# Gated DeltaNet layer on eight cores: the first transfers in another order, eight out-projections one group earlier, and two FFN tiles in the slots that they leave

## The chip, the cores and the metric

The kernel runs on all eight cores of one Trainium2 chip. Each core computes 64 of the 512 tokens and needs no result of another core. The metric is the device time of the slowest core in microseconds (us), a median of several executions.

## The reference

One layer (DEPTH is 1) on x of 512 tokens by 1024 features, float32, cut here to what matters:

```python
h = rmsnorm(x, mix_norm_w)
proj = h @ w_in                      # q, k: 8 heads of 128; v, z: 16 heads of 128; beta, a: 16 each
qkv = silu(causal_depthwise_conv(qkv, conv_w))            # 4 taps
q, k = l2norm(q), l2norm(k)          # each serves two value heads
beta = sigmoid(b);  g = -exp(a_log) * softplus(a + dt_bias)
# chunked delta rule per head: solve the unit lower triangular system L + I of each chunk,
# then S <- exp(g_last) S + k_dec^T (u - w S), o = q exp(g) S + attn (u - w S)
o = o * rsqrt(mean(o * o) + eps) * norm_w * silu(z)
x = x + o @ w_out                    # 2048 x 1024
h = rmsnorm(x, ffn_norm_w)
x = x + (silu(h @ w_gate) * (h @ w_up)) @ w_down          # hidden size 2816
return rmsnorm(x, final_norm_w)
```

## The kernel before, in words

Every core gets a window of 512 tokens that ends with its own 64. The 16 value heads are worked off in 8 groups of two heads (`delta_rule(g)`, g from 0 to 7); each group has one key head and two value heads.

**Projections.** A group needs three tiles of k and v, (g, 0), (g, 1) and (g, 2). A tile is `project_kv(g, u, k)` for k from 0 to 7, each k being three matmuls of 512 columns, because weights and inputs are split in a high and a low part. GpSimd (POOL) makes the parts `whi` and `wlo` of each half tile (a "unit" m) at lines 792 and 794, in the order of m, at most three units ahead of TensorE (PE). The tiles stream through bank 6 of PSUM (before tile (3, 0) through 6 and 7), and VectorE (DVE) empties the bank after each tile (`evac_kv`).

**The delta rule of a group.** PE does eight half levels of a triangular inverse ("half0" to "half7", lines 1085 and 1092), alternating between the two heads, and then five stages ("window0" to "window4") with the refinement, the turned values and the keys of group g + 2. Between the levels stand the hops of the state chain of group g - 1 (`HOP_AT`: "k", "z", "s", "o"), each needing ScalarE (ACT) or DVE before the next. The plan `FILL` says how many pieces of projection PE does at each step ("half", "mid", "window"); a group before the last but one has 24 pieces, and its last ones stand in the windows. Group 6 has only the 16 pieces of tiles (7, 1) and (7, 2). The last group has no tile of k or v left: its plan `FILL_LAST` gives it eight out-projections, `project_out(h)` for heads 0 to 7, one at each half. The state chain of the last group then runs by itself (the loop over t, with the out-projections that are `ahead` in between: heads 8 to 13), and heads 14 and 15 end it. All 16 heads add up in bank 6 and are added to x1 by DVE once.

**The small solve.** The diagonal 16 x 16 blocks of group g are inverted on POOL. N goes out to DRAM (`store_a(g)`, "unsolved"), comes back in blocks (`load_blocks(g)`, "blk_a"), POOL does `solve(g, part)` for four parts (lines 704, 707 and 722), and the result goes out and back (`store_solved`, `load_packed`) to be spread by DVE into `pmat`, which half0 of group g waits for. In POOL's program the parts of solve(g + 1) stand between the units of group g: parts 0 and 1 after its fourth unit, part 2 after the fifth (with `mask_rows(g + 2)` ahead of it), part 3 after the sixth; for g + 1 = 7 parts 2 and 3 both stand after unit 47, the last, and unit 47 waits until PE has used unit 44, the first half of tile (7, 1). Group 0's solve stands after unit 7, behind `mask_rows(pool, ..., 1)`, which waits for the decay rows of group 1.

**Transfers.** SyncE (SP) issues every DMA, in one order, all on one queue; a wait in that order holds back all that stands behind it. At the start: x, the first tiles, the tables, two wide tiles (q), tile 3, wide tile 2 (z, after `squares_in_bank`), tile 4, then the write of the cumulated decays and `load_rows(0)`, wide tile 3, `store_a(0)`, `load_rows(1)`, `load_blocks(0)`, wide tile 4, tile 5, wide tile 5. A wide tile, an out tile and an FFN tile have 2 MB each, a tile of k or v and a set of decay rows 0.5 MB.

**Slots at the end.** `big` 0 to 3 hold the wide tiles, then the four tiles of w_out (heads 0 to 3 in big 2, 4 to 7 in big 3, 8 to 11 in big 0, 12 to 15 in big 1), then FFN tiles. `late` 0 to 2 lie over h and the streamed weights and are free after the last unit; `last` 0 and 1 lie over the working tiles of the groups. The FFN has 11 tiles of w_gate and w_up (`gate_up(c)` uses tiles 2c and 2c + 1) and 5.5 tiles of w_down (`down(i)`); down tiles take slots as `gate_up` frees them. `big_used` counts: 2 after q, 6 after z, 7 after head 3, 8 after head 7, 9 after head 11, 10 after head 15.

## Time and profile before

| what | value |
|---|---|
| median of 3 runs | 486.24 us (484.33 to 487.73) |
| the profiled execution | 486.98 us |
| its span on the slowest core (7) | 485.2 us; all cores 477.7 to 485.2 us |
| busy on core 7 | PE 422.1 us (87%), DVE 271.0 (56%), ACT 240.3 (50%), POOL 227.8 (47%) |
| mean granted TensorE clock, core 7 | 0.974 |
| moved by DMA | 82.17 MB, mean 169 GB/s |

The profiled execution is 0.74 us above the median, and 1.8 us of it lie outside the span. Times below are microseconds from the start of the span of core 7. In this text cs is the start of the last group's own state chain (400.28 us).

### The profile page before, as it was taken

The numbers are of one execution on the slowest core, as the hardware profiler recorded it, in microseconds if no ns is written. First come the engines' busy times: TensorE is split into PE (matmuls) and PEld (weight loads), VectorE is DVE, ScalarE is ACT, GpSimd is POOL, SyncE is SP. The second block draws the span as 40 slices with busy tenths as digits, with TensorE's granted clock in tenths as the row PEclk, the third lists the DMA queues.
The fourth block names the chain that finished last, engine by engine and source line by source line (L and its number), as shares of the span: only waits on it lengthen the run. The fifth ranks groups of instructions, "written<-read, shape, count | busy, mean of one in ns | idle before, by whom it ended". The sixth has DMA issues, their size and how long they took to land.

```text
span 485.2 us, 6949 instructions; the slowest of 8 cores (477.7 to 485.2 us)
## 1 busy us (share of the span) xinstructions
PE 422.1 (87%) x2439; PEld 304.8 (63%) x2439; DVE 271.0 (56%) x560; ACT 240.3 (50%) x604; POOL 227.8 (47%) x309
## 2 busy tenths in 40 slices
PE   2899795795999899799899989989797999999996
PEld 1667453583887777688688777768685666333432
DVE  1963650863676587697758668669745654100000
ACT  4625660337746665683685676567249452121111
POOL 2442059179549839956965984995910000000000
PEclk9999998987999899999989999999989999999999
DMA  7996896660336266054234024103019969999992
GB/s 200 305 330 199 213 231 199 136 190 30 90 101 217 41 171 217 7 162 127 113 79 123 33 57 135 45 12 93 0 19 310 319 234 284 331 320 336 331 341 92
DMA packets 36083, 82.17 MB, mean 169 GB/s; under 512 B 18064, under 2 KB 27216, under 8 KB 32592
## 3 DMA queue, kind: packets, MB, share of 16 engines
q1 hardware_dynamic: 36048, 81.72, 55.5%
q8 instruction: 20, 0.33, 0.3%
q14 instruction: 15, 0.12, 0.1%
HBM read 76.70 MB, written 5.01 MB: 168 GB/s over the span
## 4 chain that ended last, share of the span: by engine, by line
PE 45%; DMA 15%; POOL 15%; DVE 14%; issue 5%; ACT 4%; SPq 1%; DVEq 0%; POOLq 0%; ACTq 0%
PE bank L843 11%; PE bank L1231 8%; DMA unsolved<-amat 5%; POOL blk_t L704 4%; PE bank L1252 4%; DMA dcmat<-decay_rows 3%; PE bank L1092 3%; DMA wraw<-in_kv_tiles 3%; DVE amat L1693 3%; PE bank L1117 3%; PE bank L893 2%; POOL blk_t L707 2%; POOL dcmat L536 2%; POOL wlo L794 2%; PE bank L1085 2%
## 5 line engine op out<-in xcount | busy, mean ns | idle before, releaser
L843 PE MATMUL bank<-h_hi,wlo 128*128 128x512 f32 x192 | 85.8, 447 | 22.0 <-POOL wlo L794 11.8
L1460 ACT CAST yr<-bank 128x256 fp32r<-128x256 f32 (+1 forms) x128 | 54.7, 479 | 81.6 <-PE bank L1092 81.5
L843 PE MATMUL bank<-h_hi,whi 128*128 128x512 f32 x192 | 78.0, 406 | 0.0
L843 PE MATMUL bank<-h_lo,whi 128*128 128x512 f32 x192 | 77.7, 404 | 0.0
L794 POOL TENSOR_TENSOR wlo<-wraw,whi 128x512 fp32r<-128x512 f32 x47 | 62.8, 1336 | 3.8
L792 POOL CAST whi<-wraw 128x512 fp32r<-128x512 f32 x47 | 37.4, 796 | 50.4 <-PE bank L843 28.6
L843 PEld LDWEIGHTS bank<-h_hi,wlo 128*128 128x128 f32 x192 | 37.6, 196 | 29.9 <-issue 20.7
L1092 PE MATMUL bank<-yr,pmat 128*128 128x256 f32 (+1 forms) x256 | 42.8, 290 | 0.5 <-ACT yr L1460 0.5
L843 PEld LDWEIGHTS bank<-h_hi,whi 128*128 128x128 f32 x192 | 37.6, 196 | 8.8
L1085 PEld LDWEIGHTS bank<-pmat,yr 128*128 128x128 f32 x192 | 28.4, 196 | 20.2 <-DVE pmat L1716 9.1
L1660 DVE SCALAR_TENSOR_TENSOR va<-raw,cols,va 128x512 f32<-128x512 f32 x48 | 38.9, 863 | 3.4 <-ACT va L1374 3.4
L1085 PE MATMUL bank<-pmat,yr 128*128 128x128 f32 x192 | 32.1, 291 | 9.9 <-DVE pmat L1716 4.9
L843 PEld LDWEIGHTS bank<-h_lo,whi 128*128 128x128 f32 x192 | 38.0, 198 | 4.3 <-issue 0.2
L1092 PEld LDWEIGHTS bank<-yr,pmat 128*128 128x128 f32 x256 | 35.1, 195 | 3.8 <-DVE pmat L1828 1.9
L704 POOL TENSOR_TENSOR blk_t<-blk_a,blk_x 64x64 f32<-64x64 f32 (+3 forms) x40 | 32.1, 810 | 2.0
L707 POOL TENSOR_TENSOR blk_t<-blk_t 64x64 f32<-64x64 f32 (+3 forms) x56 | 30.7, 549 | 4.4
L1660 DVE SCALAR_TENSOR_TENSOR kf<-raw,cols,kf 128x512 f32<-128x512 f32 x24 | 26.2, 1092 | 11.8 <-ACT kf L1383 11.6
L1828 DVE TENSOR_TENSOR pmat<-bank,cst 128x512 fp32r<-128x512 f32 x48 | 32.3, 678 | 0.5 <-PE bank L1092 0.5
L1760 DVE SCALAR_TENSOR_TENSOR rbuf<-bank,gates,vn 128x128 f32<-128x128 f32 x48 | 14.6, 346 | 30.3 <-PE bank L996 18.1
L1846 DVE SCALAR_TENSOR_TENSOR fmat<-bank,cst 128x512 fp32r<-128x512 f32 x16 | 11.0, 691 | 35.2 <-PE bank L1117 35.2
L1231 PE MATMUL bank<-big,h 128*64 128x512 f32 x64 | 28.3, 595 | 0.0
L1920 DVE TENSOR_TENSOR acts<-bank,sg 128x256 f32<-128x256 f32 (+1 forms) x6 | 2.4, 402 | 44.5 <-ACT sg L1545 44.5
(224 smaller groups left out, 841.3 us busy)
## 6 DMA issues: line engine op xcount, KB each, us to landing
big<-in_wide_tiles SPq DMA_DIRECT2D x6, 2048.0 KB, 16.1
wraw<-in_kv_tiles SPq DMA_DIRECT2D x23, 512.0 KB, 5.7
late<-in_ffn_tiles SPq DMA_DIRECT2D x5, 2048.0 KB, 16.5
big<-in_out_tiles SPq DMA_DIRECT2D x4, 2048.0 KB, 10.7
big<-in_ffn_tiles SPq DMA_DIRECT2D x4, 2048.0 KB, 11.7
dcmat<-decay_rows SPq DMA_DIRECT2D x8, 512.0 KB, 5.8
unsolved<-amat SPq DMA_DIRECT2D x8, 512.0 KB, 6.2
last<-in_ffn_tiles SPq DMA_DIRECT2D x2, 2048.0 KB, 13.4
```

The lines of the kernel that those rows point to most:

```text
L704: nc.gpsimd.tensor_tensor(tmp, wide(first, shape), wide(second, shape), ALU.mult).then_inc(solve_step, 1)
L707: nc.gpsimd.tensor_tensor(out, first, second, ALU.add).then_inc(solve_step, 1)
L792: nc.gpsimd.tensor_copy(whi[slot][:, :, :], wraw[n % RAW_RING][:, ks, :]).then_inc(hi_ready, 1)
L794: nc.gpsimd.tensor_tensor(wlo[n % RAW_RING][:, ks, :], wraw[n % RAW_RING][:, ks, :], whi[slot][:, :, :].bitcast(F32), ALU.subtract).then_i ...
L843: mm = nc.tensor.matmul(bank[stream_bank(st)][:, :], w, r[:, k, :], start=(k == 0 and j == 0), stop=(k == KD - 1 and j == 2))
L1085: mm = nc.tensor.matmul(b4[a][:, t, :], yr[:, a, t, 1, :], pmat[:, a, t, :], start=True, stop=True)
L1092: mm = nc.tensor.matmul(dst, pmat[:, a, t, :], src, start=True, stop=True)
L1231: mm = nc.tensor.matmul(bank[c % 3][j * OWN:(j + 1) * OWN, 0:width], h2[:, k % HALF, k // HALF, :], slot[:, k, cols], start=(n == 0), stop ...
L1252: mm = nc.tensor.matmul(bank[Y_BANK][hf * OWN:(hf + 1) * OWN, :], acts[:, k0 + k, :], by_rows(slot)[:, k, hf * COLS:(hf + 1) * COLS], star ...
L1460: op = nc.scalar.copy(yr[:, a, 2 * hf:2 * hf + 2, 0:parts, :], pair[:, :, 0:parts, :])
L1660: nc.vector.scalar_tensor_tensor(out=acc, in0=src, scalar=cw[:, g, 1 + tile, j:j + 1], in1=acc, op0=ALU.mult, op1=ALU.add).then_inc(done i ...
L1828: nc.vector.tensor_tensor(pmat[:, a, :, :], b4[a][:, :, :], over_tiles(LEVEL0 + i - 1), ALU.mult).then_inc(pm_done, 1)
```

## The change

- At the start SP issues tile 4, the write of the decays and `load_rows(0)` before wide tile 2, no longer after it. `store_a(g + 1)` stands ahead of `load_rows(g + 2)` for every group.
- `mask_rows(1)` moves from POOL, ahead of solve(0), to DVE, behind `evac_kv(0, 2)`.
- Heads 0 to 7 of the out-projection become the first eight pieces of group 6, which has 24 pieces now. They are a sum of their own: DVE adds it to x1 (`add_first_heads`), and bank 6 goes on to tile (7, 1).
- The last group's own plan has two pieces, heads 8 (half2) and 9 (half4). Heads 10 to 13 are the ones `ahead`: all four stand inside the state chain.
- FFN tiles 0 and 1 go into big 2 and 3 when heads 3 and 7 have been used, inside group 6. Tiles 2 to 4 go into late 0 to 2, tile 5 into big 0 (after head 11), 6 and 7 into last 0 and 1, 8 into big 1, 9 and 10 into big 2 and 3; the down tiles follow in late, big 0 and last.

```diff
-FILL_LAST = dict(zip(ORDER, [1, 0] * HALVES + [0, 0, 0, 0, 0]))
+FILL_LAST = dict(zip(ORDER, [0, 0, 0, 0, 1, 0, 0, 0, 1, 0, 0, 0, 0, 0, 0, 0] + [0, 0, 0, 0, 0]))
...
 def fill_items(g):
     if g == GROUPS - 1:
-        return [("out", 0, h) for h in range(sum(FILL_LAST.values()))]
+        return [("out", 1, h) for h in range(HEADS // 2, HEADS // 2 + sum(FILL_LAST.values()))]
     tiles = ([(g + 2, 0)] if g + 2 < GROUPS else []) + [(g + 1, 1), (g + 1, 2)]
-    return [("kv", tile, k) for tile in tiles for k in range(KD)]
+    first = [("out", 0, h) for h in range(HEADS // 2)] if g == GROUPS - 2 else []
+    return first + [("kv", tile, k) for tile in tiles for k in range(KD)]
...
             load_kv_tile(3)
-            sp.wait_ge(squares_in_bank, 1)
-            load_wide(2, 2)
             load_kv_tile(4)
 
             sp.wait_ge(gc_rows_made, 1)
             sp.dma_start(decay_rows, gc_rows[:, :]).then_inc(rows_out, 16)
             sp.wait_ge(rows_out, 16)
             load_rows(0)
+            sp.wait_ge(squares_in_bank, 1)
+            load_wide(2, 2)
             sp.wait_ge(x_squared, KD)
             sp.wait_ge(h_own_ready, KD)
             load_wide(3, 3)
...
             load_kv_tile(6)
+            store_a(1)
             load_rows(2)
-            store_a(1)
             load_blocks(1)
...
                     if u == TILES_GROUP - 1 and g + 2 < GROUPS:
+                        store_a(g + 2)
                         if g + 3 < GROUPS:
                             load_rows(g + 3)
-                        store_a(g + 2)
...
+                    if u == 0 and g == GROUPS - 2:
+                        for n in range(2):
+                            sp.wait_ge(big_used, 3 + NZ + n)
+                            load_ffn(n)
...
             sp.wait_ge(units_used, GROUPS * UNITS_GROUP)
-            for i in range(3):
+            for i in range(2, 5):
                 load_ffn(i)
             sp.wait_ge(kv_evac, GROUPS * TILES_GROUP)
             sp.dma_start(finw[:, :], fin_w).then_inc(fin_in, 16)
-
-            for n in range(NZ):
-                if n == NZ // 2:
-                    sp.wait_ge(yf_added, 2 * GROUPS)
-                    sp.wait_ge(vt_done, 2 * GROUPS)
-                    sp.wait_ge(kdec_done, 2 * GROUPS)
-                    load_ffn(5)
-                    load_ffn(6)
-                sp.wait_ge(big_used, 2 + NZ + n + 1)
-                load_ffn(3 + n if n < NZ // 2 else 5 + n)
+            sp.wait_ge(big_used, 5 + NZ)
+            load_ffn(5)
+            sp.wait_ge(yf_added, 2 * GROUPS)
+            sp.wait_ge(vt_done, 2 * GROUPS)
+            sp.wait_ge(kdec_done, 2 * GROUPS)
+            load_ffn(6)
+            load_ffn(7)
+            sp.wait_ge(big_used, 6 + NZ)
+            load_ffn(8)
...
                 if m == 7:
-                    mask_rows(pool, nc.gpsimd, 1)
                     for part in range(4):
                         solve(0, part)
...
             evac_kv(0, 2)
+            mask_rows(dve, nc.vector, 1)
             column_factors(1)
...
+            def add_first_heads():
+
+                dve.wait_ge(tail_in, 16)
+                dve.wait_ge(big_used, 4 + NZ)
+                nc.vector.tensor_tensor(x1[:, :], bank[OUT_BANK][:, :], x1[:, :], ALU.add).then_inc(own_evac, 1)
...
-            ahead = list(range(len(fill_items(GROUPS - 1)), 2 * (GROUPS - 1)))
+            ahead = list(range(HEADS // 2 + len(fill_items(GROUPS - 1)), 2 * (GROUPS - 1)))
```

## Rows read from the trace of the kernel before

**Rows 1.** Stretches: the engines' busy time (instructions), granted clock, DMA share, GB/s

```profile
294.00:334.00 40.00, 36.15 (x225) 30.24 (x225) 29.96 (x59) 25.42 (x68) 29.62 (x39) 1.00 0.27 79
334.00:370.90 36.90, 31.66 (x193) 26.34 (x194) 25.28 (x43) 18.99 (x45) 17.43 (x27) 0.95 0.26 73
370.90:400.28 29.38, 26.90 (x175) 18.89 (x176) 16.56 (x37) 16.42 (x37) 0.00 (x0) 1.00 0.85 279
418.80:480.40 61.60, 61.53 (x305) 21.96 (x304) 2.41 (x6) 8.84 (x17) 0.00 (x0) 1.00 0.91 308
```

**Rows 2.** The chain that ended last, from 37 to 99 us: start, us, what

```profile
37.05 6.44 DMA decay_rows<-gc_rows
...
65.58 2.50 POOL dcmat L536 x2
...
80.63 1.96 DMA solved<-blk_x
84.12 10.41 DMA unsolved<-amat
94.55 4.12 DMA blk_a<-unsolved
```

**Rows 3.** Stretches of the first 80 us, columns as in rows 1

```profile
37.00:44.00 7.00, 7.00 (x32) 4.76 (x31) 3.61 (x5) 4.50 (x7) 1.99 (x3) 1.00 0.54 202
44.00:56.00 12.00, 8.96 (x40) 6.98 (x39) 5.67 (x20) 6.64 (x22) 0.98 (x1) 1.00 0.75 229
56.00:80.00 24.00, 20.10 (x132) 11.99 (x130) 9.25 (x20) 10.50 (x29) 13.23 (x25) 1.00 0.94 233
```

**Rows 4.** PE in time: start, us, line, operation [idle before <-what ended it]

```profile
81.97 5.07 PE L878 MATMUL bank<-big,h_own 128*64 128x256 f32 x32 [4.92 <-DMA big<-in_wide_tiles]
...
117.41 0.77 PE L843 MATMUL bank<-h_hi,wlo 128*128 128x512 f32 x1 [5.45 <-POOL wlo L794]
...
159.66 0.54 PE L843 MATMUL bank<-h_hi,wlo 128*128 128x512 f32 x1 [1.89 <-POOL wlo L794]
```

**Rows 5.** The DMA issue at 331.68 us: KB, us from issue to landing

```profile
unsolved<-amat SPq DMA_DIRECT2D x1, 512.0 KB, 3.2
```

**Rows 6.** PE in groups 5 and 6, columns as in rows 4

```profile
323.91 0.66 PE L915 MATMUL bank<-cst,kf 128*128 128x128 f32 x4 [1.85 <-ACT kf L1339]
...
350.76 0.96 PE L996 MATMUL bank<-state,kf 128*128 128x256 f32 x2 [3.02 <-DVE state L1773]
```

**Rows 7.** The chain that ended last, one piece of either kind, columns as in rows 2

```profile
343.96 0.71 PE bank L843 x3
...
345.30 4.29 DVE amat L543 x2
...
403.21 1.01 PE bank L893 x4
```

**Rows 8.** POOL: the split of unit 47, and the last instruction of solve(7)

```profile
344.49 0.61 POOL L792 CAST whi<-wraw 128x512 fp32r<-128x512 f32 x1
...
353.93 0.29 POOL L707 TENSOR_TENSOR blk_x<-blk_t 64x64 f32<-64x64 f32 x1
```

**Rows 9.** PE in the last group, columns as in rows 4

```profile
381.19 0.66 PE L1085 MATMUL bank<-pmat,yr 128*128 128x128 f32 x4 [0.20 <-DVE pmat L1828]
...
385.81 1.08 PE L893 MATMUL bank<-big,ost 128*64 128x512 f32 x4
```

**Rows 10.** ACT in the last group: start, us, line, operation

```profile
372.03 1.28 ACT L1451 ACT_TABLE_LOAD   x1
```

**Rows 11.** The stretch in which the last tiles stream in, columns as in rows 1

```profile
402.00:474.00 72.00, 70.44 (x367) 28.47 (x367) 8.28 (x27) 12.24 (x29) 0.00 (x0) 1.00 0.99 329
```

**Rows 12.** Issues at 393.13 and 448.80 us: KB, us to landing

```profile
big<-in_ffn_tiles SPq DMA_DIRECT2D x1, 2048.0 KB, 8.7
...
big<-in_down_tiles SPq DMA_DIRECT2D x1, 1024.0 KB, 28.2
```

**Rows 13.** PE at the end, columns as in rows 4

```profile
478.44 1.89 PE L1252 MATMUL bank<-big,acts 128*64 128x512 f32 x8
```

More of the change, by code:

```diff
@@ L885, in project_out @@
                 s = (h // HALF + 2) % SLOTS
-                if h == 0:
-                    stream_free(STREAM.index(("out", 0)))
+                if h % (HEADS // 2) == 0:
+                    stream_free(STREAM.index(("out", h // (HEADS // 2))))
                 if h % HALF == 0:
```

28 lines of the change are left out of this document (16 added, 12 removed).

## The prediction

> **What bounds the kernel now.** I read the stretches first, one per group, because each group has its own limit [rows 1]. From group 1 on a group takes 36.9 to 43 us, and PE is busy in 36.15 of the 40.0 us of group 5: there TensorE is the limit, apart from single stalls. In group 6, with 16 pieces of projection for 24, it is busy 31.66 of 36.9; in the last group 26.90 of 29.38; in the FFN 61.53 of 61.60.
>
> Then the chain of waits for the first 100 us [rows 2]. It hardly touches PE there: it runs through the write of the decays, the mask on POOL, the trip of the solved blocks, the store of N of group 1 (10.41 us) and its way back (4.12 us). The stretches show how full the queue is: in 37 to 44 us the DMA engines have a share of 0.54, in 44 to 56 of 0.75, in 56 to 80 of 0.94 [rows 3]. PE stands still for 4.92 us until wide tile 5 is there at 81.9, and for 5.45 us behind POOL's `wlo` at 117.41 [rows 4]. Last the end: from 402 to 474 us the DMA engines have a share of 0.99 at 329 GB/s [rows 11]. So two things are close to each other in the FFN, PE and the stream of weights, and the question for every gain ahead of it is whether the stream comes forward too.
>
> **The first transfers.** The write of the decays takes 6.44 us with wide tile 2 ahead of it; a small write into a queue that has just run empty takes 1.96 us [rows 2]. So the write lands at 39.2 and not 43.5, and all of rows 0 starts 4.3 us earlier. But wide tiles 2 and 3 then both stand ahead of the store of N(0). Such a tile costs the engines about 6.4 us (2.10 MB at 329 GB/s, rows 11). Idle time that can be filled: 0.25 of 12 us in 44 to 56, 3.0 us, of which I count 2, since some of it is latency [rows 3]. The store then lands 6.4 - 4.3 - 2 = 0.1 us later than before, and what follows it in the queue (blocks, wide tile 4, tile 5, wide tile 5) as well. PE's start of z(3) at 81.97 stays: 0 us, from -1 to +4.3.
>
> **mask_rows(1) on DVE.** POOL loses 2.50 us and a copy ahead of solve(0), which would be done 2.5 us earlier. Its result has to leave through the queue in which wide tile 5 lands at 81.9, so the trip that began at 80.63 gains about 0.3 us, and half0 of group 0 waits for z(3) anyhow. What hides DVE's added mask (2 operations; DVE is busy 9.25 of 24 us in 56 to 80 [rows 3]) is this same wait; if wide tile 5 came 3 us earlier, it would be worth up to 2.5 us. Cost 0. An operation of DVE with two inputs in SBUF can be stretched beside POOL: `unit_plus_n` at 345.30 took 4.29 us for two [rows 7]. The Trainium skill (SBUF — State Buffer, Who interferes with whom) has such an operation and a reading GpSimd operation exclude each other for a whole instruction, which speaks against this move; by it the sum would change by nothing, as the same cover holds up to 4 us.
>
> **The store ahead of the rows.** The store of N(1) takes 10.41 us behind tile 6 and rows 2. Alone a store takes 3.2 us [rows 5]. With the rows behind it, it lands some 3 us earlier; the blocks are issued then, but stand behind the rows in the queue, so of 4.12 us 1 us comes back less the overlap: the blocks arrive about 2.8 us earlier, plus 0.3 from above, 3.1 us. POOL's chain from there (solve(1), units 11 and 12) ends in the stall of 5.45 us at 117.41, which has room for all of it: -3.1 us, from 0 to -5. In later groups a tile stands behind rows and store, and the blocks behind all three: 0.5 us per group where POOL is what PE waits for. Such a stall is at 159.66 (1.89 us), one more of the same kind in group 3: -1.0 in all, from 0 to -3; behind these stalls the granted clock is at half for a while (0.88 to 0.96 in such groups), which may go with them. Front in all: **-4.1 us**, from +4.3 to -8.
>
> **Group 6.** It gets 24 pieces, eight of them out-projections of 1.01 us where a piece of k or v has 0.71 [rows 7]. From group 5: 36.15 us of PE, less the turned keys and products of a group 8 that isn't there (12 small matmuls from 323.91, 1.5 us [rows 6]), plus 8 x 0.3 = 2.4, makes 37.1. The stall of 3.02 us at 350.76 goes, as the long operations of DVE run beside POOL's solve, which moves away; also ACT's 1.85 us before the keys. I leave 1.1 us idle: 38.2 for 36.9, **+1.3 us**, from 0 to +3.5. Unit 47 now waits for the twelfth piece (half5), some 20 us into the group; two splits and solve(7, 2) and (7, 3) took from 344.5 to 354.2 [rows 8], so they end at 30 and the block is back at 34, with 38 to go: covered. The two FFN tiles are issued at 6 and 12 us of the group and have landed by 25, before SP stores the solved block: covered. DVE's new addition takes the place of an evacuation at the same step as in other groups: 0. SP's waits for heads 3 and 7 stand ahead of `store_solved(7)`, which comes 18 us later: 0.
>
> **Group 7.** Six of eight out-projections go, 6.1 us of PE. Not all was on the path. The first three stand before 378 us, where ACT's table load at 372.03, 1.1 us after PE's start, and the taps behind it set the pace [rows 10]; the fourth ends 0.2 us before PE has to wait for DVE's pmat [rows 9]. The gain is in the three of half5 to half7 (385.81 and two more alike [rows 9]): 0.9 + 0.3 + 1.0 = 2.3 us, because the state chain takes part of the middle one. With PE and not ACT last at the border of the groups, the table load follows 0.5 and not 1.1 us after PE's start: 0.6 more. **-2.9 us**, from 0 to -4.5. In the state chain of the last group the four pieces inside it stay; the two behind it go, but 0.3 us of them at most was on the path.
>
> **The stream at the end.** Before and after, five FFN tiles are in when the state chain begins; two of them earlier now. The sixth needs head 11 used, and on SP tiles 6 and 7 stand behind this wait, though their own slots are free at cs. Head 11 now has the place of head 9, which ends at 404.22, cs + 3.9 [rows 7]. Before, the stream ran without a gap from the landing of tile 4 at 401.8 (393.1 + 8.7), cs + 1.5, to the last half tile at 477.0 (448.8 + 28.2) [rows 12]: 75.2 us for 11.5 tiles, 6.54 each. After, the same 11.5 tiles start at cs + 3.9 with an idle queue, where a tile costs 8.7 - 6.5 = 2.2 us more: the last lands at cs + 81.3, before at cs + 76.7. PE used the last half tile at 478.44, 1.4 us after its landing [rows 13]. So 4.6 - 1.4 = **+3.2 us** come back, from 1.0 (no start-up) to 4.2 (a rate 1% lower).
>
> **Sum.** -4.1 + 1.3 - 2.9 + 3.2 = -2.5 us against the profiled 486.98; the median is 0.74 lower: 486.24 - 2.5 = **483.7 us**.
>
> **Rivals.**
> 1. PE stays the limit of the FFN. The stream keeps up, because the two tiles in group 6 do count, or the queue runs faster after the pause. Then the last term goes and the 0.3 us behind the chain count: -6.0, 480.2 us. For it: PE busy 61.53 of 61.60 us now. Against it: a DMA share of 0.99. It decides when the last half tile lands less than 78.2 us after cs.
> 2. Slower: N(0) behind two wide tiles. If none of the idle time in 44 to 56 us is filled and the start isn't earlier either (the decays also wait for other engines), wide tile 5 lands 6.4 us later less what PE's side has spare, that is none: z(3) begins at 88.3. Less the swap's 3.9: +2.5 in front, and +1.3 - 2.9 + 3.2 behind: +4.1, 490.3 us. It decides from a landing of the store after 62 us (now 60.3). For it: the share of 0.94 from 56 us on leaves nothing to catch up with. Against it: the queue's 0.54 in 37 to 44 us.
> 3. The thinned group 7 loses its clock. PE would stand still in parts of the first 7 us of the group. Granted clock: after the stall of 3.02 us in group 6 the mean fell to 0.95, some 1.6 us lost. With it: -0.9, 485.3 us. The Trainium skill (TensorE: Matmul & The Clock Gate, What's actually happening) calls the throttled state the default, which activity releases; by this rule a group with less work is the place for it.
> 4. The change does nothing for the chain of group 0, because the blocks of group 1 arrive no earlier: front -1, total +0.6, 486.8 us.
>
> **Chances.** Forecast 0.40 (482 to 485.5), rival 1 0.22, rival 2 0.12, rival 3 0.12, rival 4 0.14. A difference of 1% (4.9 us) is about what a measurement of this kernel can tell from none. Faster by over 1%: nearly all of rival 1 and a little of the forecast with a larger front, 0.25; slower by over 1%: a part of rival 2, 0.06; within: 0.69. Range 479.5 to 488.6: it leaves out the far half of rival 2 and a front of over 7 us.
>
> **What the profile will show.** The write of the decays in about 2 us and amat(0) some 4 us earlier; z(3) still waiting for wide tile 5 at about 82; the blocks of group 1 at 95 to 96, and the stall at 117 shortened to 2 or 3 us; group 6 at 38 and group 7 at 26 to 27 us; the DMA queue empty for some 8 us before cs + 4, and waits of PE for `big` or `last` in the down-projection. A front that gains nothing, or down tiles that PE doesn't wait for, would make the forecast wrong.

## The result: slower by half a per cent, and the profile after

| what | before | after |
|---|---|---|
| median of 21 runs each | 485.51 us (482.38 to 491.85) | 489.93 us (485.42 to 522.41) |
| the profiled execution | 486.98 us | 489.93 us |
| its span on the slowest core | 485.2 us (core 7) | 488.1 us (core 5) |
| mean span of the eight cores | 482.1 us | 479.4 us |

The ratio of the times is 1.0055, with an interval of 1.003 to 1.0081; here and below ratios and means leave out the executions in which a die ran longer at a lower clock (the 522.41 us is one), so 1.0055 is not the ratio of the two medians. The forecast was 483.7 us, 0.5% faster. In the two profiled executions the mean core got 2.7 us faster and the slowest 2.9 us slower, and the time is that of the slowest. The 2.7 us belong mostly to the one execution of the kernel before, a long one. Over 14 executions of the changed kernel the mean of the eight cores is 479.6 us and the slowest core 486.5; over 27 of the kernel before, made beside e1_front, they are 479.8 and 485.4. So the mean core hardly gained, and the slowest lost about 1 us. The stages below come from one profiled execution of each kernel.

Span after the change, and mean granted clock, of the fastest core and of three that come up below:

```profile
core 1: 485.8 us, clock 0.965
...
core 4: 469.9 us, clock 0.980
core 5: 488.1 us, clock 0.968
core 6: 480.8 us, clock 0.978
```

Cutting the span where PE starts half0 of each group, the last group's own chain and the FFN gives the length of every stage. Mean over the eight cores, in us, here and for the main experiments:

| kernel | start | g0 | g1 | g2 | g5 | g6 | g7 | chain | FFN | span |
|---|---|---|---|---|---|---|---|---|---|---|
| before | 85.1 | 45.3 | 40.1 | 40.2 | 40.0 | 37.2 | 29.4 | 18.5 | 61.6 | 482.1 |
| after | 82.6 | 44.2 | 42.4 | 39.8 | 39.8 | 37.0 | 28.4 | 19.6 | 61.9 | 479.4 |
| e1_front | 83.2 | 43.3 | 42.9 | 39.9 | 40.2 | 36.2 | 29.4 | 18.5 | 61.8 | 479.7 |
| e3_unit | 83.8 | 43.1 | 39.3 | 39.6 | 39.5 | 37.1 | 27.5 | 19.3 | 62.2 | 475.3 |
| e7_before_unit | 85.0 | 45.0 | 39.1 | 40.1 | 39.9 | 32.6 | 29.4 | 18.5 | 61.6 | 475.9 |
| e8_front_unit | 83.3 | 43.6 | 39.8 | 39.9 | 39.5 | 32.1 | 29.3 | 18.5 | 61.6 | 471.2 |
| e9_tail_unit | 83.1 | 45.1 | 39.3 | 40.5 | 39.9 | 36.6 | 28.5 | 19.4 | 62.3 | 479.4 |
| e12_pool_waits | 83.6 | 43.8 | 39.9 | 39.6 | 39.7 | 33.4 | 29.4 | 18.5 | 61.8 | 473.3 |

The start differs by up to 3 us between runs of like kernels (82.2 us in e2_tail, which starts as the kernel before does); the other columns are steadier. Group 1 after is 38.6 to 41.4 us on five cores and 46.7, 46.6 and 44.7 us on cores 1, 5 and 6. The stretches of core 5 (us; busy time and instructions of PE, weight loads, DVE, ACT, POOL; granted clock; DMA share; GB/s), groups 0, 1, 5, 6, 7, chain and FFN, of which the last five answer to [rows 1]:

```profile
85.98:130.38 44.40, 34.09 (x213) 28.85 (x213) 34.49 (x78) 25.05 (x63) 31.40 (x38) 0.91 0.35 110
130.38:177.01 46.63, 41.48 (x225) 35.39 (x225) 28.46 (x56) 24.03 (x65) 26.09 (x37) 0.86 0.29 98
...
297.00:336.65 39.65, 36.16 (x225) 30.23 (x226) 29.63 (x59) 25.40 (x68) 29.57 (x39) 1.00 0.26 71
336.65:373.81 37.16, 36.79 (x222) 26.79 (x222) 22.73 (x42) 19.30 (x45) 16.33 (x27) 1.00 0.37 123
373.81:401.99 28.18, 23.10 (x155) 18.53 (x156) 17.85 (x39) 16.27 (x37) 0.00 (x0) 0.94 0.57 233
401.99:421.86 19.87, 16.91 (x90) 8.75 (x90) 6.75 (x24) 4.64 (x19) 0.00 (x0) 0.91 0.71 263
421.86:483.42 61.56, 61.56 (x305) 21.99 (x304) 2.42 (x6) 8.81 (x16) 0.00 (x0) 1.00 0.86 308
```

Core 5 after against core 7 before: start -1.0, group 0 -2.1, **group 1 +6.4**, groups 2 to 5 -0.7 together, group 6 +0.3, group 7 -1.2, chain +1.4, FFN 0, end -0.1: +3.0 us, the whole difference of the spans (2.95). So one group, which the change touches only through what arrives earlier, holds the loss between these two cores. In it PE does its 225 instructions at a mean clock of 0.86; the same group on core 7 before had 0.96. PE's wait for `wlo` near the end of group 0 and its two longest waits in and at the start of group 1, on core 5 (start, us, line, operation, idle before and what ended it):

```profile
112.51 0.47 PE L846 MATMUL bank<-h_hi,wlo 128*128 128x512 f32 x1 [0.80 <-POOL wlo L798]
...
130.38 1.08 PE L1088 MATMUL bank<-pmat,yr 128*128 128x128 f32 x4 [3.24 <-DVE qterm L1893]
149.96 1.16 PE L999 MATMUL bank<-state,kf 128*128 128x256 f32 x2 [3.01 <-DVE state L1777]
```

Of the stalls behind POOL's `wlo` [rows 4], the one of 5.45 us has 0.80 left and the one of 1.89 us is gone from group 1. In their place stands one of 3.24 us at the border, and one of 3.01 us in group 1, which is nearly to the hundredth the stall that group 6 had [rows 6] and has no longer. DVE at that place:

```profile
144.39 4.40 DVE L544 TENSOR_TENSOR amat<-amat,cst 128x512 f32<-128x512 f32 x2
148.72 0.68 DVE L1842 TENSOR_TENSOR pmat<-bank,cst 128x512 fp32r<-128x512 f32 x1
149.32 0.59 DVE L1777 SCALAR_TENSOR_TENSOR state<-state,gates,bank 128x128 f32<-128x128 f32 x2
```

and POOL beside it:

```profile
142.80 2.84 POOL L537 TENSOR_TENSOR dcmat<-dcmat,cst 128x512 f32<-128x512 f32 x2
145.60 2.64 POOL L708 TENSOR_TENSOR blk_t<-blk_a,blk_x 64x512 f32<-64x512 f32 x1
```

The pair at 144.39 is `unit_plus_n(2)`: DVE adds the unit matrix to N of both heads. (The expectations below also call it the pair of column factors; it is this instruction pair, line 543 or 544.) It takes 1.3 to 1.7 us in most other groups. Here DVE ends 0.55 us after POOL's long product does, and `pmat` and `state`, which PE needs, are queued behind it. This 0.55 us returns everywhere. The 14 traces hold 1792 single additions of this kind; 160 of them take over 1.5 us, and each of these ends 0.54 to 0.56 us after an addition, subtraction or product of POOL that ended while it ran. Alone, one takes 0.68 us. The 34 that take over 2.5 us all stand beside POOL's product of 64x512. So a pair takes 1.28 us alone, up to 3.0 where one of its additions is held up, and 4.3 to 4.4 where both are and the second by the product. Before the change the same neighbours stood 5.8 us apart, on core 7:

```profile
150.16 2.99 POOL L536 TENSOR_TENSOR dcmat<-dcmat,cst 128x512 f32<-128x512 f32 x2
...
144.40 1.71 DVE L543 TENSOR_TENSOR amat<-amat,cst 128x512 f32<-128x512 f32 x2
```

Counted from the start of group 1 (133.45 before, 130.38 after), POOL's mask came at +16.7 and comes at +12.4, since the blocks of group 2, for which POOL waits, land at +4.2 and not at +7.4 (134.53 and 140.83). And the pair came at +11.0 and comes at +14.0. The reason for this second shift is the clock, seen in the stretch from the start of group 1 to the pair on core 5 and then, for comparison, on core 3:

```profile
130.38:144.39 14.01, 13.54 (x66) 11.72 (x67) 7.24 (x14) 4.30 (x9) 8.69 (x20) 0.78 0.21 60
```

```profile
127.30:138.20 10.90, 10.90 (x68) 9.58 (x69) 7.59 (x13) 4.60 (x10) 4.76 (x11) 1.00 0.51 102
```

The same 14 us of core 5 hold two instructions fewer than 10.9 us of core 3. The half clock begins at 129.6 us, within the wait of 3.24 us at the border, and lasts to 136.4. So the two meet where POOL's blocks are early and PE's start into the group is slow. Seven profiled executions have the pair at half3 in group 1 (before, after, e1_front, e2_tail, e4_fill, e10_store, e11_wide), 56 cores. On 8 of them it takes 4.4 us: there it always begins 1.59 us behind the start of the mask, the border wait is 3.23 to 3.37 us, and the blocks of group 2 land 3.8 to 5.0 us into the group. Before, the pair was ahead of the mask on all eight cores.

The border wait goes with the stall, in every trace. On each of the 112 cores of the 14 kernels PE either waits 3.0 to 5.9 us for `wlo` near the end of group 0 and 1.1 to 1.2 us at the border, as core 7 before and core 3 after:

```profile
111.50 0.76 PE L846 MATMUL bank<-h_hi,wlo 128*128 128x512 f32 x1 [4.62 <-POOL wlo L798]
...
127.27 0.63 PE L1088 MATMUL bank<-pmat,yr 128*128 128x128 f32 x4 [1.15 <-DVE qterm L1893]
```

or it waits 0.8 us for `wlo` and 3.2 to 3.4 at the border, as core 5 after. The second kind is 41 of 64 cores with the whole early part and 12 of 32 with the start of the kernel before, and it isn't the quick one: groups 0 and 1 together take 86.1 us on these cores and 81.6 on the others with the early part, 87.4 and 83.8 without it. All 8 collisions are of this kind.

How much of this is the early part's doing is less sure. The 8 are 6 cores in 24 with the whole early part (after 3, e1_front 2, e4_fill 1) and 2 in 32 without (e2_tail 1, e10_store 1, before and e11_wide 0). e2_tail has the first transfers of the kernel before, so the collision doesn't need the early part. That it becomes more frequent with it rests on these few counts and on the spread of the cores: over 8 to 27 executions each, the slowest core lies 6.9, 6.8 and 8.5 us above the mean core in after, e1_front and e4_fill, for 5.3 to 6.3 in the kernel before and 5.0 in e2_tail.

### The profile page after: what moved, and what is told of

Its sections match the earlier page's. It is cut to its first block, busy times and chain, and to the rows that moved or that the text cites. A ratio compares the mean times of both kernels' runs of the same rounds, so it can differ in the third digit from the quotient of the medians.

```text
span 488.1 us, 6951 instructions; the slowest of 8 cores (469.9 to 488.1 us)
## 1 busy us (share of the span) xinstructions
PE 425.9 (87%) x2439; PEld 307.2 (63%) x2439; DVE 275.0 (56%) x564; ACT 240.4 (49%) x604; POOL 227.8 (47%) x306
## 4 chain that ended last, share of the span: by engine, by line
PE 48%; DVE 20%; DMA 8%; POOL 6%; issue 5%; ACT 5%; DVEq 0%; ACTq 0%; POOLq 0%
PE bank L846 11%; PE bank L1234 8%; PE bank L1255 4%; PE bank L1095 4%; PE bank L896 4%; DVE kdec L1711 3%; PE bank L1088 3%; DMA unsolved<-amat 3%; DVE amat L1696 3%; PE bank L1120 3%; PE bank L1020 2%; DVE amat L544 2%; DMA blk_a<-unsolved 2%; PE bank L999 2%; POOL blk_t L708 2%
## 5 line engine op out<-in xcount | busy, mean ns | idle before, releaser
L1463 ACT CAST yr<-bank 128x256 fp32r<-128x256 f32 (+1 forms) x128 | 54.8, 480 | 89.4 <-PE bank L1095 89.0
L846 PE MATMUL bank<-h_hi,wlo 128*128 128x512 f32 x192 | 86.2, 449 | 13.7 <-DVE wlo L1577 8.5
L846 PE MATMUL bank<-h_hi,whi 128*128 128x512 f32 x192 | 78.2, 407 | 0.0
L798 POOL TENSOR_TENSOR wlo<-wraw,whi 128x512 fp32r<-128x512 f32 x47 | 62.2, 1324 | 3.8
L1088 PE MATMUL bank<-pmat,yr 128*128 128x128 f32 x192 | 33.7, 301 | 15.4 <-DVE pmat L1719 6.2
L1088 PEld LDWEIGHTS bank<-pmat,yr 128*128 128x128 f32 x192 | 29.5, 204 | 24.8 <-DVE pmat L1719 12.2
L1095 PE MATMUL bank<-yr,pmat 128*128 128x256 f32 (+1 forms) x256 | 43.9, 295 | 0.3 <-DVE pmat L1842 0.3
L846 PEld LDWEIGHTS bank<-h_lo,whi 128*128 128x128 f32 x192 | 38.2, 199 | 4.3 <-issue 0.2
L1663 DVE SCALAR_TENSOR_TENSOR va<-raw,cols,va 128x512 f32<-128x512 f32 x48 | 38.6, 856 | 1.7 <-ACT va L1377 1.7
L1095 PEld LDWEIGHTS bank<-yr,pmat 128*128 128x128 f32 x256 | 36.1, 200 | 2.7 <-DVE pmat L1842 2.5
L708 POOL TENSOR_TENSOR blk_t<-blk_a,blk_x 64x64 f32<-64x64 f32 (+3 forms) x40 | 34.4, 866 | 2.0
L1842 DVE TENSOR_TENSOR pmat<-bank,cst 128x512 fp32r<-128x512 f32 x48 | 32.3, 680 | 0.0
L726 POOL TENSOR_SCALAR blk_a<-blk_a 64x256 f32<-64x256 f32 x8 | 7.2, 898 | 53.7 <-DMA blk_a<-unsolved 53.7
L1860 DVE SCALAR_TENSOR_TENSOR fmat<-bank,cst 128x512 fp32r<-128x512 f32 x16 | 11.1, 691 | 27.5 <-PE bank L1120 27.5
```

Source lines behind the costliest of these rows:

```text
L708: nc.gpsimd.tensor_tensor(tmp, wide(first, shape), wide(second, shape), ALU.mult).then_inc(solve_step, 1)
L798: nc.gpsimd.tensor_tensor(wlo[n % RAW_RING][:, ks, :], wraw[n % RAW_RING][:, ks, :], whi[slot][:, :, :].bitcast(F32), ALU.subtract).then_i ...
L846: mm = nc.tensor.matmul(bank[stream_bank(st)][:, :], w, r[:, k, :], start=(k == 0 and j == 0), stop=(k == KD - 1 and j == 2))
L1088: mm = nc.tensor.matmul(b4[a][:, t, :], yr[:, a, t, 1, :], pmat[:, a, t, :], start=True, stop=True)
L1095: mm = nc.tensor.matmul(dst, pmat[:, a, t, :], src, start=True, stop=True)
L1463: op = nc.scalar.copy(yr[:, a, 2 * hf:2 * hf + 2, 0:parts, :], pair[:, :, 0:parts, :])
```

## The experiments

**The early part and the late part, each alone.** e1_front is the kernel before with the three edits of the start:

```diff
-            sp.wait_ge(squares_in_bank, 1)
-            load_wide(2, 2)
             load_kv_tile(4)
...
             load_rows(0)
+            sp.wait_ge(squares_in_bank, 1)
+            load_wide(2, 2)
...
+                        store_a(g + 2)
                         if g + 3 < GROUPS:
                             load_rows(g + 3)
-                        store_a(g + 2)
...
-                    mask_rows(pool, nc.gpsimd, 1)
...
+            mask_rows(dve, nc.vector, 1)
```

> The kernel before with the early part of the change alone: tile 4, the decays and rows 0 ahead of wide tile 2, the store of N ahead of the rows in every group, mask_rows(1) on DVE. Out-projections and FFN slots as before. Theory C (collision): POOL's small solve comes earlier in group 1, and on some cores its long products then stand beside DVE's unit_plus_n, which takes 4.4 us there and not 1.4, with a stall of PE of 3 us and a stretch at half the clock behind it. So group 0 ends 3 to 4 us earlier on every core, group 1 takes 46 us and not 41 on two to four of the eight, and the slowest core is no faster: ratio to before 0.997 to 1.005, the mean of the cores 2 to 4 us lower. Theory T (the loss is at the end, in the groups that lost their out-projections): the whole gain of the front shows, ratio 0.990 to 0.994.

Measured: ratio 1.0009 (0.9973 to 1.0044). Group 0 is 2 us shorter, the pair takes 4.4 us in group 1 on cores 2 and 3, and group 1 lasts 47.4 and 46.6 us there. In the profiled execution the mean span is 2.4 us shorter, the longest isn't. Over 12 executions the mean core takes 478.8 us, for 479.8 before: the gain is 1 us.

e2_tail is the changed kernel with those edits undone:

```diff
             load_kv_tile(3)
+            sp.wait_ge(squares_in_bank, 1)
+            load_wide(2, 2)
...
-                        store_a(g + 2)
...
                             load_rows(g + 3)
+                        store_a(g + 2)
...
-            mask_rows(dve, nc.vector, 1)
```

> The changed kernel with the early part put back: only the eight out-projections in group 6, the last group's two pieces, and the FFN tiles' slots. Theory C: group 6 about as long as before (37 us), the last group 1 us shorter, its own chain 1 us longer, the FFN unchanged: ratio 0.997 to 1.003. Theory T: the end loses what the result shows: ratio 1.005 to 1.010. The step of the prediction on the stream of weights would give 1.003 with PE waiting for down tiles.

Measured: 0.9999 (0.997 to 1.0027). Group 6 37.1, group 7 28.1, chain 19.6, FFN 62.3 us: 147.1 together for 146.7 before. On core 2 the pair takes 4.4 us here too, and group 1 45.3. The eight out-projections bring nothing. The two parts measure nothing each and 0.55% together; with intervals of 0.3% to either side this doesn't show that one makes the other worse. Neither alone explains the loss, so the next runs go for the mechanisms.

**The pair moved in group 1** (e3_unit, on the changed kernel):

```diff
-                    if n == UNIT_HALF and g + 1 < GROUPS:
+                    if n == (1 if g == 1 else UNIT_HALF) and g + 1 < GROUPS:
```

> The changed kernel with one number changed: in group 1 DVE adds the unit to N(2) beside half1 and not beside half3, so ahead of POOL's long products. Theory C: no core takes over 42 us for group 1, the operation takes under 2.6 us on all cores, and the slowest core gains 3 to 5 us on the changed kernel: ratio to before 0.995 to 0.999. A rival (the length of group 1 on the slow cores comes from the earlier transfers or the clock itself, and the long operation is its sign): group 1 stays at 46 us on some cores, ratio 1.004 to 1.007 as in the changed kernel.

Measured: 0.9964 (0.9926 to 1.0003), so 0.9% below the changed kernel's ratio, as expected from the collision and not from the rival. No core has a group 1 over 41.5 us, and the mean of group 1 falls from 42.4 to 39.3. On the slowest core the FFN now has 65.6 us, and there PE waits for a down tile:

```profile
469.86 7.07 PE L1255 MATMUL bank<-last,acts 128*64 128x512 f32 x24 [2.13 <-DMA last<-in_down_tiles]
```

That is the stream's term of the forecast. Why it shows on this core isn't settled: six of the others take 61.6 us there and one 62.5, though four of the seven reach the FFN earlier.

**The plan of the last group** (e4_fill, and e5_unit_fill, which has both edits):

```diff
-FILL_LAST = dict(zip(ORDER, [0, 0, 0, 0, 1, 0, 0, 0, 1, 0, 0, 0, 0, 0, 0, 0] + [0, 0, 0, 0, 0]))
+FILL_LAST = dict(zip(ORDER, [0, 0, 1, 0, 1, 0, 0, 0, 0, 0, 0, 0, 0, 0, 0, 0] + [0, 0, 0, 0, 0]))
-CHAIN_HEADS = ((1, 1), (0, 1), (0, 1))
+CHAIN_HEADS = ((1, 1), (0, 1), (0, 0))
```

Why this might help is seen in the changed kernel's last group on core 5, first PE, then the stretches around the same times:

```profile
378.71 1.21 PE L1027 MATMUL bank<-zbuf,kdec 128*128 128x128 f32 x4 [2.19 <-ACT zbuf L1434]
379.84 1.98 PE L896 MATMUL bank<-big,ost 128*64 128x512 f32 x4
...
415.35 0.33 PE L1048 MATMUL bank<-cst,of 128*128 128x128 f32 x1 [1.41 <-DVE of L1795]
416.14 3.57 PE L896 MATMUL bank<-big,ost 128*64 128x512 f32 x8 [0.46 <-ACT ost L1449]
```

```profile
375.20:378.60 3.40, 1.32 (x12) 1.11 (x10) 1.76 (x3) 3.39 (x7) 0.00 (x0) 1.00 0.86 352
378.60:382.20 3.60, 3.49 (x9) 1.66 (x10) 1.98 (x5) 1.03 (x3) 0.00 (x0) 0.53 0.99 423
...
412.50:416.00 3.50, 1.27 (x12) 0.67 (x10) 0.35 (x1) 1.64 (x7) 0.00 (x0) 1.00 0.97 412
416.00:420.00 4.00, 3.57 (x8) 0.69 (x8) 0.18 (x1) 0.09 (x1) 0.00 (x0) 0.57 1.08 360
```

PE is busy 1.32 of 3.40 us, then 1.27 of 3.50, and right behind each the granted clock is at half: an out-projection takes 1.98 us for 1.08, the last two 3.57.

> The changed kernel with its last eight heads at other places: the two pieces of the last group at half1 and half2 (where PE waits 2.2 us for ACT), and of the four inside the last state chain one behind it (where PE waits 1.4 us). If the waits in the thinned places cost twice, themselves and by the half clock behind them, both stretches at half clock go: last group 26 to 27 us and not 28.4, chain 18.5 and not 19.6, ratio 0.994 to 0.998 of the changed kernel's, that is 0.999 to 1.003 to before. If the clock falls by chance and not by these waits: no change to the changed kernel, 1.004 to 1.007.

Measured: 1.0049 (1.0021 to 1.0078), a ratio as the expectation gave it for a clock that falls by chance, though the two stages came out as it gave them for the waits. Group 7 26.9 and chain 18.2 us on the mean, the chain's last two heads in 1.94 us:

```profile
417.13 1.94 PE L896 MATMUL bank<-big,ost 128*64 128x512 f32 x8 [0.46 <-ACT ost L1449]
```

In this execution the slowest core (2) has the pair at 4.4 us, a group 1 of 46.2 us and a group 2 of 43.3: a gain of 2.9 us behind a larger loss that the edit leaves alone. But over 10 executions the mean core takes 479.6 us, as after the change, so the gain of 2.9 us is not the rule; the next two runs show why.

> The changed kernel with both repairs: the unit added beside half1 in group 1, and the last eight heads at the other places of the run before. If the two losses (DVE beside POOL's long products in group 1, half clock behind the waits of the thinned stretches) are what the change lost, they add up: group 1 at most 42 us, last group 27, chain 18.2, ratio to before 0.988 to 0.994. Against it: PE now comes to the FFN some 5 us earlier than in the kernel before, and the FFN took 62.5 us on average and up to 63.8 in the run before, 61.6 before the change; if the stream of weights holds it, 2 to 3 us of it are lost there and the ratio is 0.994 to 0.998.

Measured: 0.9956 (0.9916 to 0.9996), hardly below e3_unit. On cores 0, 1 and 7 group 7 lasts 31.7 to 31.8 us, on the others 26.4 to 26.8. The slowest core's group 7:

```profile
367.36:399.19 31.83, 27.36 (x156) 22.88 (x156) 17.43 (x38) 16.46 (x37) 0.00 (x0) 0.79 0.61 206
```

The clock is 0.79 here: the same plan gives 26.8 or 31.8 us, as the clock falls or not. The chain is another matter: in e4_fill, e5_unit_fill and e6_stream it takes 18.2 us on all 24 cores and never falls to half clock, for 19.4 to 19.9 us and half clock on all eight cores after. There the removed wait did take the half clock with it. And the FFN takes 64.8 us on this core, which is the stream.

**The order of the last tiles** (e6_stream, on e5_unit_fill): FFN tiles 6 and 7 ahead of the wait for head 11.

```diff
-            sp.wait_ge(big_used, 5 + NZ)
-            load_ffn(5)
             sp.wait_ge(yf_added, 2 * GROUPS)
...
             load_ffn(7)
+            sp.wait_ge(big_used, 5 + NZ)
+            load_ffn(5)
```

> As the run with both repairs, and on SP FFN tiles 6 and 7 are issued before the wait for head 11, tile 5 behind it. If the stream of weights holds the end of the FFN in that run: FFN back at 61.6 us on nearly all cores, 1 to 2 us faster. If PE waits in the down-projection come from something else: FFN as in that run, difference under 0.5 us.

Measured: 0.9883 (0.9818 to 0.9948). The FFN takes 61.7 us on the mean for 63.2. So the wait for head 11 was what held the stream. By the two ratios the order is worth some 0.7%, though their intervals overlap and this one has four executions. Group 7 still has cores at 31.8 and 33.3 us.

**The kernel before, with the pair moved** (e7_before_unit). Nothing of the change is in it.

```diff
-                    if n == UNIT_HALF and g + 1 < GROUPS:
+                    if n == (1 if g in (1, 6) else UNIT_HALF) and g + 1 < GROUPS:
```

> The kernel before with one number changed: in groups 1 and 6 DVE adds the unit to N beside half1. It measures the collision by itself. Before, the operation takes 4.3 us in group 6 on seven of eight cores and PE waits 3 us behind it; group 6 then takes 36.9 to 38.5 us. Theory C: the pair takes 1.3 to 2 us on all cores, group 6 takes 33 to 34 us, ratio 0.990 to 0.995. A rival (in group 6 other waits stand behind this one): group 6 stays at 36 us or more, ratio 0.997 to 1.001.

Measured: 0.9858 (0.9804 to 0.9911), more than expected (0.990 to 0.995) and the largest effect that one edit of the given kernels had. Group 6 takes 32.0 to 32.3 us on seven of the eight cores, for 36.9 to 38.5 on seven before. Its stretch on core 5, and the pair:

```profile
332.55:364.61 32.06, 29.91 (x193) 24.97 (x194) 22.01 (x43) 18.97 (x45) 17.46 (x27) 1.00 0.23 68
```

```profile
337.65 1.28 DVE L543 TENSOR_TENSOR amat<-amat,cst 128x512 f32<-128x512 f32 x2
```

Against [rows 1]: 32.06 us for 36.90, PE busy 29.91 for 31.66, clock 1.00 for 0.95. The stall of 3.02 us and its half clock were the price of group 6. Before, the pair at 345.30 [rows 7] stood beside POOL's product of the small solve, and ended 0.55 us after it:

```profile
346.41 2.63 POOL L704 TENSOR_TENSOR blk_t<-blk_a,blk_x 64x512 f32<-64x512 f32 x1
```

Group 1 adds 1 us on the mean (39.1 for 40.1).

**Which part of the change remains good** (e8_front_unit and e9_tail_unit, both with the pair at half1 in groups 1 and 6):

Each has its part of the change whole, as in e1_front and e2_tail, and this edit:

```diff
-                    if n == UNIT_HALF and g + 1 < GROUPS:
+                    if n == (1 if g in (1, 6) else UNIT_HALF) and g + 1 < GROUPS:
```

> The kernel before, with the early part of the change (order of the first transfers, N stored ahead of the rows, the mask of group 1 on DVE) and with DVE's column factors moved to half1 in groups 1 and 6; the tail as before. Theory (the pair of column factors collides with POOL's long operations, and the early part is good for some 2 to 3 us of its own): no pair over 3 us in groups 1 and 6 on any core, group 6 at 32 to 33 us, group 1 at 38 to 41 on all cores, start plus group 0 about 127 to 128 us (before 130), FFN 61.6 to 62.5; ratio to before 0.976 to 0.985, at or below that of the kernel before with the factors alone (0.986). Rival (the early part is worth nothing once the collision is gone, since what arrives early waits): the same 0.986 within 0.004. Rival (the stream of weights bounds the end): FFN 63 to 65 us, ratio 0.986 to 0.992.

> The kernel before, with the late part of the change alone (eight out-projections in group 6, FFN slots, the last group's plan) and the column factors at half1 in groups 1 and 6. Theory (without the collision group 6 has no idle time to fill, so that the eight heads cost it nearly all of their 8 us of PE less what the stalls gave, and the thinned last group gives back too little): group 6 at 37, group 7 at 28 to 29, chain of the last group 19.6, the three together 84 to 86 against 80.0 of the kernel before with the factors alone; ratio 0.992 to 0.998. Rival (moving the heads is neutral or good by itself): the three together at 80 to 82, ratio 0.980 to 0.987.

Measured: e8_front_unit 0.9807 (0.9745 to 0.9869), median 479.13 us: faster than both given kernels, and the lowest ratio here, though e7_before_unit and e12_pool_waits lie within its interval. e9_tail_unit 0.9958 (0.9922 to 0.9994). The stretches of group 6, group 7 and the chain on their slowest cores, first with the early part and then with the late one:

```profile
330.84:362.90 32.06, 29.92 (x193) 24.95 (x194) 22.00 (x43) 19.01 (x45) 17.12 (x27) 1.00 0.27 91
362.90:392.27 29.37, 26.90 (x175) 18.88 (x176) 16.54 (x37) 16.43 (x37) 0.00 (x0) 1.00 0.76 264
392.27:410.75 18.48, 16.91 (x97) 9.11 (x97) 6.76 (x24) 4.66 (x19) 0.00 (x0) 1.00 1.00 356
```

```profile
332.03:368.89 36.86, 36.49 (x221) 26.86 (x221) 22.87 (x42) 19.51 (x46) 16.93 (x27) 1.00 0.36 124
368.89:397.54 28.65, 24.31 (x155) 20.12 (x156) 17.85 (x39) 16.03 (x36) 0.00 (x0) 0.88 0.61 229
397.54:416.98 19.44, 16.47 (x89) 8.79 (x89) 6.75 (x24) 4.63 (x19) 0.00 (x0) 0.91 0.70 218
```

79.9 us against 85.0. Without the collision group 6 has only 2.1 us of idle PE to fill, so the heads cost it 4.8 us, and group 7 and chain together give nothing back.

**Which early edit moves the blocks** (e10_store: the store ahead of the rows alone; e11_wide: the order of the wide tile alone; one execution each).

In e10_store:

```diff
+                        store_a(g + 2)
                         if g + 3 < GROUPS:
                             load_rows(g + 3)
-                        store_a(g + 2)
```

> The kernel before, with N of the next groups stored ahead of the rows instead of behind them, and nothing else. It asks which part of the early change brings the blocks of groups 1 and 2 forward. If it is this swap: the store of N(1) takes 3 to 6 us for 10.4, the blocks of group 1 land at 88 to 93 us (before 88 to 99), those of group 2 at 128 to 134 (before 130 to 141), and some cores show a pair of column factors over 4 us in group 1. If the order of the wide tiles is what does it: blocks as before, and no such pair in group 1.

In e11_wide:

```diff
-            sp.wait_ge(squares_in_bank, 1)
-            load_wide(2, 2)
             load_kv_tile(4)
...
             load_rows(0)
+            sp.wait_ge(squares_in_bank, 1)
+            load_wide(2, 2)
```

> The kernel before, with wide tile 2 issued behind the decays and the rows of group 0, and nothing else. If this order is what brings the blocks forward: the write of the decays 2 to 3 us for 6.4, the blocks of group 1 3 to 5 us earlier than before. If the store of N(0) pays it back behind two wide tiles (each some 6.4 us): start of z(3) and blocks of group 0 at the same time as before or up to 2 us later, blocks of group 1 as before within 1 us.

Measured: counted from the start of group 0, the blocks of group 1 land at +9.3 us before, +6.3 in e10_store, +6.0 in e11_wide and +4.8 with the whole early part in e1_front (means over the cores; 94.4, 87.9, 89.4 and 88.0 us). The other kernels with the old start have +8.2 to +8.6. In e10_store the store of N(1) takes 5.8 us for 9.8, and core 0 has the collision, with group 1 at 46.2 us; first DVE, then POOL:

```profile
141.74 4.41 DVE L543 TENSOR_TENSOR amat<-amat,cst 128x512 f32<-128x512 f32 x2
```

```profile
140.16 2.85 POOL L536 TENSOR_TENSOR dcmat<-dcmat,cst 128x512 f32<-128x512 f32 x2
142.96 2.64 POOL L704 TENSOR_TENSOR blk_t<-blk_a,blk_x 64x512 f32<-64x512 f32 x1
```

In e11_wide no core has a pair over 2.6 us in group 1, and group 0 is 43.7 us for 45.3. Its write of the decays took 2.9 us, its store of N(0) 10.4 (core 4), and blocks 0 come no later. The times are 484.72 and 487.76 us, one run each, which tells no difference. Both edits bring the blocks forward, and their effects add only in part. Which of them brings the collision isn't shown: one execution each, and e2_tail, which has neither, meets it on one core too. `mask_rows(1)` on DVE wasn't tried alone.

**The neighbour taken away instead of the pair** (e12_pool_waits, on e1_front). The pair stays at half3, and DVE's program is not changed.

```diff
                 elif m > 9 and part == 4:
+                    if g in (1, 6):
+                        pool.wait_ge(a_done, 2 * (g + 2))
```

> The kernel before with the early part of the change, the column factors left at half3 where they were, and POOL made to wait in groups 1 and 6 until DVE has done both column factors before it starts the mask and part 2 of the small solve. DVE's program isn't touched. Theory (the pair of column factors is slow because POOL's long operations run beside it): the pair takes 1.3 to 2 us in groups 1 and 6 on every core for 4.3 to 4.4 us, group 6 at 32 to 34.5 us (37 before; POOL's parts 2 and 3 come up to 4 us later, which the rest of the group covers), no group 1 over 43; ratio to before 0.978 to 0.990. Rival (the pair is slow at half3 for a reason of its own, its place in DVE's order or the tables it reads): still 4.3 us in group 6, group 6 at 36 to 38, ratio 0.998 to 1.004, as with the early part alone. Rival (the wait of POOL costs what it saves, unit 8 of the weights or the solved block coming late): pair short but groups 1 and 6 no shorter.

Measured: 0.9821 (0.9769 to 0.9873), for 1.0009 of the same kernel without the wait. DVE and then POOL in group 1 on core 5:

```profile
142.11 1.28 DVE L543 TENSOR_TENSOR amat<-amat,cst 128x512 f32<-128x512 f32 x2
```

```profile
143.45 0.29 POOL L533 COPY qhat<-dcmat 128x128 f32<-128x128 f32 x1 [3.01 <-DVE amat L543]
143.82 2.52 POOL L536 TENSOR_TENSOR dcmat<-dcmat,cst 128x512 f32<-128x512 f32 x2
146.30 2.20 POOL L704 TENSOR_TENSOR blk_t<-blk_a,blk_x 64x512 f32<-64x512 f32 x1
```

POOL stands still for 3.01 us, and the group doesn't pay for it: it takes 39.8 us here. The pair begins 14.0 us into group 1, as on core 5 after the change, behind the same wait of 3.24 us, and takes 1.28 us for 4.40; this is the closest comparison of all, 39.8 us for 46.6. POOL's product takes 2.20 us for 2.64. (Its mask takes 2.52 for 2.84, but after the change the half of it that is longer ends where the pair begins.) On core 6, the slowest, the pair takes 2.54 us beside the split of a unit, and group 1 42.9. In group 6 the pair takes 2.3 to 2.6 us on every core, not the 1.3 to 2 expected, since the split of the last unit still stands beside it, and the group 33.3 to 33.6 us. So it is the neighbour on POOL that makes the pair long, and not the pair's place on DVE; that is shown from both sides, by moving either of them.

## Why the prediction was wrong

**What bounds the kernel.** That TensorE is the limit of each group "apart from single stalls" was right, but the forecast filed the stall of group 6 under things that go. It named the cause, DVE's operations beside POOL's solve, and didn't ask what taking away this cause alone would be worth: with the pair moved in groups 1 and 6 it is 1.4% of the time (e7_before_unit). (Its upper figure for the groups, 43 us, is too high for core 7: from the first half level of group 1 to that of group 2 it is 40.2 us.)

**The first transfers.** The write of the decays took 2.48 us and landed at 39.5 (forecast 39.2), and the store of N(0) landed at 60.3 (forecast 60.4):

```profile
37.01 2.48 DMA decay_rows<-gc_rows
...
49.91 10.37 DMA unsolved<-amat
60.29 4.89 DMA blk_a<-unsolved
```

These are from core 5's chain of waits and answer to [rows 2]. Stretches of the same core, for [rows 3]: the queue's share is 0.30 and then 0.99, so the idle time in 44 to 56 us was filled, all of it where I had counted two thirds.

```profile
37.00:44.00 7.00, 7.00 (x33) 4.76 (x31) 2.62 (x4) 4.52 (x6) 0.95 (x2) 1.00 0.30 73
44.00:56.00 12.00, 12.00 (x48) 8.53 (x47) 7.83 (x22) 8.63 (x24) 0.94 (x1) 1.00 0.99 311
```

z(3) began at 79.83 behind the same wait for wide tile 5 (3.31 us). Over the runs with the early part the mean start is that of those without it within 1 us: 0, as forecast, and rival 2 is out.

**The store ahead of the rows: the step that failed.** The forecast let the blocks of group 1 arrive 3.1 us earlier. Counted from the start of group 0 they did, by 3.5 us on the mean (+9.3 to +5.8). What failed is the sentence behind it, that the stall at 117.41 "has room for all of it", with 0.5 us more in groups 1 and 3: -4.1 us in front. Group 0 gained 1.1 us on the mean (1.4 over all runs with the early part against those without), because losing the stall doesn't shorten the group. The five cores without it after the change have a group 0 of 44.4 to 45.8 us, the three that keep it 41.6 to 44.4: in its place stands the wait at the border, 3.24 us on five cores after and on two before, 2.45 us on the mean for 1.67. That wait brought half clock into group 1, and this together with the earlier mask put DVE's pair beside POOL, on three cores. It cost them 4 to 6 us. The prediction had the price of it in its own rows, 4.29 us [rows 7], and had weighed it for `mask_rows(1)`, at a place where it cost nothing. It asked what the moved operation meets, and not what the operations meet that come earlier because of it. On the slowest core the start and groups 0 and 1 together measured +3.4 for -4.1; on the mean core they measured -1.3, of which -2.4 is the start, which differs as much between like kernels.

The Trainium skill (SBUF — State Buffer, Who interferes with whom) says that a DVE instruction with two inputs in SBUF contends with a GpSimd instruction that reads SBUF, and calls the port pair that they share an exclusive lock. The traces agree: each held-up addition ends 0.54 to 0.56 us after POOL's instruction, the pair grows by 3.1 us, and POOL's product, which begins before DVE's first addition has ended, grows by 0.44 us.

**Group 6.** Forecast +1.3 us, from 0 to +3.5. Measured -0.2 on the mean and +0.3 between the two slowest cores; PE is busy 36.79 of 37.16 us, forecast 37.1 of 38.2. The stall went as forecast: POOL's solve moved away from the pair (1.3 us on every core). All covers held, that of the solved block with little to spare: it was back 36.4 us into a group of 37.2, for 34 in the forecast. What was missed is that this idle time could be had without the heads.

**Group 7 and rival 3.** Forecast -2.9 us (its own terms, 0.9 + 0.3 + 1.0 and 0.6, give 2.8), and -0.3 in the chain at most. Measured -1.0 and **+1.1** on the mean. Rival 3, the loss of the clock in the thinned group, had a chance of 0.12 and 1.6 us as its price. It was true: half clock stands in group 7 on six cores, which take 28.1 to 30.2 us, and not on cores 3 and 6, which take 27.0. As it falls also into the chain, on all eight cores (0.91 there on core 5), where the rival hadn't looked, the two stages together miss the forecast by 1.9 + 1.1 = 3.0 us or more. e4_fill, which fills the two gaps, has 26.9 and 18.2, the second of which e5_unit_fill and e6_stream repeat and the first not.

**The stream.** Tile 5 was issued at 405.97, 4.0 us after the chain's start, as forecast (3.9). But 11.5 tiles then took 70.9 us (to 476.85), not 77.4, and the last landed 74.9 us after the chain's start, where rival 1 asked for less than 78.2. The queue ran at 412 GB/s in 412.5 to 416 us and at 401 in 460 to 470, for 329 over the same stage before; why, no run here separates. On seven of the eight cores the FFN stayed at 61.6 to 61.8 us, on core 2 it took 63.8: +0.3 on the mean and 0 on the slowest, for +3.2. The mechanism is real (e3_unit's 2.13 us, and e6_stream takes it away), but the start-up term of 2.2 us and the rate were mis-sized, and on the slowest core rival 1 was right.

**The sum.** Forecast for the profiled execution -2.5, measured +2.95. Front +3.4 for -4.1, groups 2 to 5 -0.7 (the forecast had them in the front), group 6 +0.3 for +1.3, group 7 and chain +0.2 for -2.9, stream 0 for +3.2. In the tail the misses of +3.1 (group 7 and chain) and -3.2 (stream) cancelled; the front decided.

**What stays open.** What puts a core into the one kind or the other in group 0 (the stall behind `wlo` or the wait at the border), and so which cores can meet the collision, isn't settled; it differs from run to run, in kernels with the old start too. Each statement on single cores rests on one profiled execution per kernel, and how the 0.55% divides between the collision, the thinned tail and chance isn't measured: the early part alone, collision included, has 1.0009. Nor is it known why the same plan of the last group keeps the clock on some cores and loses it on others.

## What to carry to other kernels

Before bringing a wait on a second engine forward, list what that engine does next and what will then run beside it: two operations that exclude each other can cost more than the wait did. Where a pair of instructions takes three times its usual time in one group, first ask what stood beside it, because moving it by two steps may be worth more than any reordering of work. When the metric is the slowest core, a collision on one core in four can undo what the mean gains: look at the spread of the cores in each stage, and at the mean of many executions before a gain in one profile is believed.

## What the runs showed of the hardware

- Two DVE additions of 128x512 (float32, both inputs in SBUF) took 1.28 us alone, 4.4 us beside POOL's mask and product of 64x512, 4.3 beside its split and product, 2.3 to 2.6 in group 6 beside the split alone (e12_pool_waits). Each held-up addition ended 0.54 to 0.56 us after POOL's instruction (160 of 160), and POOL's product took 2.64 us for 2.20.
- After the two stretches above in which PE was busy for 1.32 and 1.27 us the granted clock fell to half (0.53 and 0.57 in the stretches behind them), and so it did at the stall of 3.01 us in group 1. In e5_unit_fill and e6_stream half clock lasted 13.7 to 17.1 us within group 7 on five of 16 cores, which took 5 to 6.5 us longer than most others of the same program.
- The DMA queue moved 412 and 423 GB/s in two stretches of 3.5 us some 5 us after it had begun again (the stretches under e4_fill), against 329 GB/s over 72 us of steady work [rows 11].
